# Stick breaking's queries in one product with the tokens stationary, two strips a head pair, and another order at the block's end

## The chip, the cores and the metric

The kernel runs on all 8 cores of one Trainium2 chip, in two dies of four cores. Each core computes 128 of the 1024 output tokens. The metric is the device time of the slowest core in microseconds, the median of several executions. One execution was also profiled; its trace is of core 7, the slowest. Times in the text are counted from the start of that core's span.

## The reference

A trunk of two layers on x of shape (1, 1024, 1024) in float32: native sparse attention with a SwiGLU, then stick-breaking attention with a SwiGLU, RMSNorms ahead of each, a last RMSNorm. The change touches the stick-breaking layer, its output projection and the start of the last SwiGLU:

```python
q, k, v = jnp.split(h @ w_in, 3, axis=-1)        # 16 heads of 64; q * HEAD_DIM ** -0.5
z = jnp.einsum('bhqd,bhkd->bhqk', qc, k)
log_1m_beta = jnp.where(before, -jax.nn.softplus(z), 0.0)
suffix = lax.cumsum(log_1m_beta, axis=3, reverse=True) - log_1m_beta
a = jnp.where(before, jnp.exp(-jax.nn.softplus(-z) + suffix), 0.0)
o = jnp.einsum('bhqk,bhkd->bqhd', a, v)          # then o @ w_out, residual
h = h + (silu(y @ w1) * (y @ w3)) @ w2           # y = rmsnorm(h); D_FF = 2816
```

The weights of a distant key are a product of many factors below one. The kernel computes only the last 320 tokens for each core (RECENT) and sets a flag if some product has not died out to below 1.2e-38; only then does a second, full path run (`If` in build_trunk, L4138).

## The kernel before, in words

All of the stage that matters here is in recent_stick_and_tail (from L3386). Features lie on the partitions, tokens along the free dimension. Every product is made of three: both factors are split into a high part (fp32r) and a low part, and high x high, high x low and low x high are summed in PSUM.

**Strips.** A strip is 128 columns of the 1024 x 1024 weight for keys, values or queries, loaded as 512 KB. SP loads it into one of two W buffers (Strips.load, L320), as soon as the low split two strips before is done. ACT casts it to WHI (split_high, L326), DVE subtracts for WLO (split_low, L331), PE multiplies it: 24 matmuls (8 k-tiles x 3) with the strip stationary and 320 tokens moving (L144); for queries 128 tokens move. A head pair takes three strips: keys, values, queries. There are 8 pairs, 24 strips.

**A pair.** ACT casts keys to k1 in four copies (L3543), DVE makes their low part klo (L3709). Queries go to q1 in the same way (L3561, L3718). PE: scores of a head, two matmuls (L3910, L3911). ACT: two sigmoids, keep and beta (L3570, L3574). POOL masks both (L3684). DVE: a scan over 320 for the running product (L3743), times beta (L3749), end flag (L3750). PE turns values and both heads' weights, three transposes each (L3926), DVE copies each out of PSUM (L3733); PE forms values x weights, three matmuls a head, which the trace lists as x6 (L3938), DVE drains them to own_mix (L3758).

**Order.** Each engine's list is written out by hand. PE in pair j: strip (j+1, keys), products of pair j-1's second head, scores of head 0, turn of the values, strip (j+1, values), scores of head 1, turn, strip (j+1, queries), products of head 0, turn. DVE in pair j: queries' low part, split, drain, copy, weights of head 0, keys' low part, split, copy, weights of head 1, split, copy.

**Tail.** The output projection and the SwiGLU are 74 pieces of 512 KB (TAIL, L3170): 8 "out", 44 "up", 22 "down". SP loads each into a ring of PREFETCHED = 19 slots, the first 19 beside the last 19 strips, from then on one for each low split. Each piece has a split into one of SPLITS = 4 buffers (piece_high L3591, piece_low L3771) and six matmuls of 512 columns (L3965). OUT_WHEN (L3383) says between which steps of pair 7 the "out" pieces stand. add_h adds the residual H (L3976); keep_h (L3777) copies the sum out of PSUM, then comes the turn, the gain, high and low part of y, and the first "up" piece.

**End.** SP stores both halves of the output and waits for them inside the block (L3521); then the flag is read and the branch taken.

Of the kernel before, what the change touches and what calls it, by code (L numbers as in the profile page):

```python
# [3381 lines left out]
PREFETCHED = 19  # L3382
OUT_WHEN = ((0, 1), (2,), (3,), (4,), (5,), (6,))  # L3383


def recent_stick_and_tail(nc, m, tag, span, norm, w_in, tail_w, final_gain, out):  # L3386
# [16 lines left out]
    q1 = put("q1", [P, 2, P], F32R)  # L3403
    at = put("at", [P, 2, nt, P])
    beta = put("beta", [P, 2, nt * P])
# [3 lines left out]
    assert o <= m.big + 6 * t  # L3409
    mix_hi = m.at(f"lmixhi{tag}", m.big + 6 * t, [P, KT, P], F32R)  # L3410
    mix_lo = m.at(f"lmixlo{tag}", m.big + 7 * t, [P, KT, P], F32R)
    splits_at = [m.big + 8 * t, m.big + 10 * t, m.st, m.st + 2 * t]
# [7 lines left out]
    flat = m.at(f"lflat{tag}", m.big + 12 * t, [P, 7, 2, HALF])  # L3420
    ring = [strided[:, 2 * i:2 * i + 2, 0:HALF] for i in range(12)] + [flat[:, i] for i in range(7)]
# [10 lines left out]
    def feature_block(first, k0, k1_):  # L3432
# [5 lines left out]
    (k_hi, k_done, k_free, q_hi, q_done, v_done, z_ready, kept_ready, kept_cut, beta_ready, beta_cut, scanned, a_ready, turned,  # L3438
     kept, values, drained, one, ended, counted, flagged, pool_begun) = sems(
        nc, f"s{tag}", "khigh", "kdone", "kfree", "qhigh", "qdone", "vdone", "zready", "keepready", "keepcut", "betaready",  # L3440
# [4 lines left out]
     silu, hidden, hid_turned, hid_high, hid_low, finished, stored) = sems(  # L3445
        nc, f"t{tag}", "high", "low", "taken", "gainin", "mixhigh", "mixlow", "hkept", "rooted", "scaled",
        "yturned", "ykept", "yhigh", "ylow", "silu", "hidden", "hidturned", "hidhigh", "hidlow", "finished", "stored")
# [13 lines left out]
    def strip_out(s):  # L3461

        return m.PS[:, s % 3, :]
# [7 lines left out]
    def turn_psum(j, which):  # L3471
        return m.PS[:, END_BANK_TURN + turn_index(j, which) % 2, 0:nt * P]

# [9 lines left out]
    def strip_index(j, which):  # L3483
        return 3 * j + which

    def strip_columns(which):
        return LAST if which == 2 else span

    def source(j, which):
        return strip_of(w_in, (1, 2, 0)[which] * PAIRS + j)  # L3490
# [8 lines left out]
    with nc.Block() as block:  # L3499
        @block.sync  # L3500
        def _(sp):
# [18 lines left out]
            sp.wait_ge(stored, 32)  # L3520

        @block.scalar
        def _(act):
            def split(j, which):
                s = strip_index(j, which)
                if j < PAIRS:
                    st.split_high(act, s, s % 2, s // 2 + 1)

            def strip_ready(j, which):
                s = strip_index(j, which)  # L3530
                act.wait_ge(st.multiplied, s + 3)
                return strip_out(s)
# [22 lines left out]
            def queries_high(j):  # L3555
                q = strip_ready(j, 2)
                if j:

                    act.wait_ge(z_ready, 2 * j)
                for h in range(2):  # L3560
                    last = nc.scalar.activation(q1[own(h), h, :], q[own(h), 0:P], ACT.Copy, scale=QSCALE)  # L3561
                last.then_inc(q_hi, 1)

            def sigmoids(j, h):
                i = 2 * j + h

                act.wait_ge(z_ready, i + 1)
                if i >= 2:
                    act.wait_ge(scanned, i - 1)
                nc.scalar.activation(keep[:, i % 2, 0:n], z_psum(i), ACT.Sigmoid, scale=-1.0).then_inc(kept_ready, 1)  # L3570
                if i >= 2:

                    act.wait_ge(turned, turn_index(j - 1, h + 1) + 1)
                nc.scalar.activation(beta[:, i % 2, 0:n], z_psum(i), ACT.Sigmoid).then_inc(beta_ready, 1)  # L3574
# [6 lines left out]
            def piece_high(i):  # L3581
                act.wait_ge(loaded[i % PREFETCHED], 16 * (i // PREFETCHED + 1))

                if i in (2, 3):
                    act.wait_ge(st.low, 3 * PAIRS + 2)
                if i == 3:
                    act.wait_ge(st.multiplied, 3 * PAIRS + 2)
                if i >= SPLITS:

                    act.wait_ge(taken, i - SPLITS + 1)  # L3590
                nc.scalar.copy(whi[i % SPLITS][:], ring[i % PREFETCHED]).then_inc(high, 1)  # L3591
# [39 lines left out]
            norm.high_parts(act, lambda which: split(0, which))  # L3631
            keys_high(0)
            split(0, 2)
            values_kept(0)
            split(1, 0)
            for j in range(PAIRS):
                queries_high(j)
                split(j + 1, 1)
                sigmoids(j, 0)
                keys_high(j + 1)  # L3640
                split(j + 1, 2)
                values_kept(j + 1)
                sigmoids(j, 1)
                split(j + 2, 0)
                if j >= 2:
                    mix_high_part(j - 2)
                if j == PAIRS - 2:
                    piece_high(0)
                    piece_high(1)
            piece_high(2)  # L3650
            piece_high(3)
            mix_high_part(PAIRS - 2)
            piece_high(4)
            piece_high(5)
            mix_high_part(PAIRS - 1)
            for i in range(6, last_out + 4):
                piece_high(i)
            root_table()
            for k in range(2):
                act.wait_ge(h_kept, k + 1)  # L3660
                squares_of(0, k, h[:, k, :])
                if k == 0:
                    first_half_mean(0)
                y_high_part(k)
            root(0)
            tasks = tasks_of(gate, keep_hidden)
            for i in range(last_out + 4, len(TAIL)):
# [12 lines left out]
        def _(pool):  # L3680
# [6 lines left out]
            for i in range(HEADS):  # L3687
# [5 lines left out]
                cut(beta[:, i % 2, 0:P], 0.0, beta_cut)  # L3693

        @block.vector
        def _(dve):
            def split(j, which):
                s = strip_index(j, which)
                if j < PAIRS:
                    st.split_low(dve, s, s % 2)  # L3700

            def keys_low(j):
# [4 lines left out]
                z = strip_out(strip_index(j, 0))  # L3707
# [5 lines left out]
            def queries_low(j):  # L3713

                dve.wait_ge(q_hi, j + 1)
                q = strip_out(strip_index(j, 2))
                for h in range(2):
                    last = nc.vector.scalar_tensor_tensor(  # L3718
                        out=q1[other(h), h, :], in0=q[own(h), 0:P], scalar=QSCALE, in1=q1[own(h), h, :].bitcast(F32),
                        op0=ALU.mult, op1=ALU.subtract)  # L3720
                last.then_inc(q_done, 1)
# [13 lines left out]
            def weights(j, h):  # L3735
# [12 lines left out]
                b = beta[:, i % 2, 0:n]  # L3748
# [18 lines left out]
            def piece_low(i):  # L3767
                dve.wait_ge(high, i + 1)
                if i == 3:
                    dve.wait_ge(st.multiplied, 3 * PAIRS + 2)  # L3770
                nc.vector.tensor_tensor(wlo[i % SPLITS][:], ring[i % PREFETCHED], whi[i % SPLITS][:].bitcast(F32),  # L3771
                                        ALU.subtract).then_inc(low, 1)

            def keep_h(k):

                dve.wait_ge(taken, last_out + 1)
# [35 lines left out]
            norm.scale_and_low_parts(dve, lambda which: split(0, which))  # L3812
# [5 lines left out]
            split(0, 2)  # L3818
            split(1, 0)
            for j in range(PAIRS):  # L3820
                queries_low(j)
                split(j + 1, 1)
# [3 lines left out]
                weights(j, 0)  # L3826
                keys_low(j + 1)
                split(j + 1, 2)
                keep_turned(j, 1)
                weights(j, 1)  # L3830
                split(j + 2, 0)
                if j >= 2:
                    mix_low_part(j - 2)
                if j == PAIRS - 1:
                    piece_low(2)
                keep_turned(j, 2)
                if j == PAIRS - 2:
                    piece_low(0)
                    piece_low(1)
            piece_low(3)  # L3840
            mix_low_part(PAIRS - 2)
            piece_low(4)
            drain(PAIRS - 1)
            piece_low(5)
            mix_low_part(PAIRS - 1)
            for i in range(6, last_out + 3):
                piece_low(i)
            for k in range(2):
                keep_h(k)
            for k in range(2):  # L3850
                y_kept_part(k)
            for k in range(2):
                y_low_part(k)
            inverse_root(0)
# [9 lines left out]
            for i in range(last_out + 3, len(TAIL)):  # L3864
# [14 lines left out]
        def _(pe):  # L3879
            def strip(j, which):  # L3880
                if j >= PAIRS:
                    return
                s = strip_index(j, which)
                if j and which == 0:

                    pe.wait_ge(k_done, j)
                if j and which == 1:

                    pe.wait_ge(v_done, j)
                if j and which == 2:  # L3890

                    pe.wait_ge(q_done, j)
                if which == 2:
                    cols = LAST
                else:
                    cols = span
                pe.wait_ge(st.low, s + 3)
                strip_products(nc, strip_out(s), m.WHI[:, s % 2], m.WLO[:, s % 2], m.XH, m.XL, KT,
                               cols).then_inc(st.multiplied, 1)

            def scores(j, h):
                i = 2 * j + h
                if h == 0:

                    pe.wait_ge(k_done, j + 1)
                    pe.wait_ge(q_done, j + 1)
# [299 lines left out]
```

## Time and profile before

| what | us |
|---|---|
| median of 3 runs (1051.3 to 1059.09) | 1052.37 |
| the profiled execution | 1057.17 |
| its span on core 7 (cores: 1042.7 to 1055.1) | 1055.1 |
| busy: PE, DVE, ACT, POOL | 942.7, 659.7, 546.6, 183.0 |

The span is from the first to the last instruction of the slowest core; the execution's own time is 2.1 us more. PE is a matmul's busy time, PEclk the clock granted to it, 1.00 being 2.4 GHz and 0.50 1.2 GHz. A waiting engine isn't busy. "L3771" is a line of the kernel; a tile's name in the rows ends in r for this path (lbetar).

### The profile page before, as it was taken

What the parts mean: (1) busy time and instruction counts of PE and PEld (TensorE: products, weight loads), DVE (VectorE), ACT (ScalarE), POOL (GpSimd) and SP (SyncE); (2) the same over time, 40 slices, a digit from 0 to 9 for tenths busy, and PEclk for the clock granted to TensorE, in tenths of its full rate; (3) what the DMA queues carried; (4) which work ended last, traced back from release to release, by engine and by line L of the source; (5) the groups of instructions that cost most, each with busy time, mean ns of one, the idle gap of its engine ahead of it and who ended that gap; (6) DMA issues with size and microseconds to landing.
All of it is one profiled execution on the core that took longest, in us unless ns stands there. A gap on an engine that the chain in (4) does not pass through costs nothing. (4 is left out here: it accounts for less than half of the span.)

```text
span 1055.1 us, 15192 instructions; the slowest of 8 cores (1042.7 to 1055.1 us)
## 1 busy us (share of the span) xinstructions
PE 942.7 (89%) x5736; PEld 855.3 (81%) x5736; DVE 659.7 (63%) x1013; ACT 546.6 (52%) x920; POOL 183.0 (17%) x215
## 2 busy tenths in 40 slices
PE   4999999958889898986689999999968999689996
PEld 3878888958788797976689999999968889468885
DVE  5653622666979898874354545444555777478775
ACT  7343421546787877764444333333455555267664
POOL 4400000054765757420000000000000000000000
PEclk9999999967999999998889999999988999698887
DMA  8212231310000000003234444443425875269960
GB/s 240 49 60 92 68 108 40 111 26 2 1 8 2 8 2 1 2 1 120 80 100 160 141 149 151 147 154 140 136 85 156 226 233 165 77 191 307 319 223 22
DMA packets 40428, 113.44 MB, mean 108 GB/s; under 512 B 5652, under 2 KB 6200, under 8 KB 40352
## 3 DMA queue, kind: packets, MB, share of 16 engines
q1 hardware_dynamic: 39280, 110.74, 33.2%
q0 software_dynamic: 1072, 1.69, 0.6%
q8 instruction: 47, 0.77, 0.3%
q14 instruction: 29, 0.24, 0.1%
HBM read 111.89 MB, written 0.52 MB: 107 GB/s over the span
## 5 line engine op out<-in xcount | busy, mean ns | idle before, releaser
L144 PE MATMUL PS<-XH,WHI 128*128 128x320 f32 (+3 forms) x872 | 278.9, 338 | 45.5 <-DVE WLO L331 30.0
L144 PE MATMUL PS<-XL,WHI 128*128 128x320 f32 (+3 forms) x872 | 273.7, 332 | 0.0
L144 PE MATMUL PS<-XH,WLO 128*128 128x320 f32 (+3 forms) x872 | 273.3, 331 | 0.0
L326 ACT CAST WHI<-W 128x1024 fp32r<-128x1024 f32 (+1 forms) x129 | 132.7, 1029 | 178.8 <-PE PS L144 149.4
L144 PEld LDWEIGHTS PS<-XH,WHI 128*128 128x128 f32 (+1 forms) x872 | 167.8, 193 | 60.0 <-issue 22.5
L331 DVE TENSOR_TENSOR WLO<-W,WHI 128x1024 fp32r<-128x1024 f32 (+1 forms) x129 | 156.6, 1214 | 95.4 <-ACT WHI L326 94.9
L144 PEld LDWEIGHTS PS<-XL,WHI 128*128 128x128 f32 (+1 forms) x872 | 168.6, 193 | 8.9
L144 PEld LDWEIGHTS PS<-XH,WLO 128*128 128x128 f32 (+1 forms) x872 | 168.4, 193 | 8.9
L2399 ACT CAST rppr<-PS 128x384 fp32r<-128x384 f32 (+2 forms) x160 | 74.7, 485 | 36.3 <-PE PS L2755 34.2
L2622 DVE TENSOR_TENSOR rppr<-PS,rppr 128x384 fp32r<-128x384 f32 (+2 forms) x160 | 84.4, 557 | 13.8 <-ACT rppr L2399 13.0
L2610 DVE TENSOR_REDUCE rnmr<-PS 128x1 f32<-128x640 f32 (+3 forms) x80 | 76.7, 959 | 11.3 <-PE PS L2744 10.4
L3684 POOL TENSOR_SCALAR_AFFINE_SELECT lkeepr<-lkeepr 128x128 f32<-128x128 f32 x16 | 4.7, 293 | 430.5 <-ACT lkeepr L3570 430.5
L2755 PE MATMUL PS<-ident,rtr 128*128 128x128 f32 x388 | 66.6, 283 | 10.8 <-DVE rppr L2622 8.0
L2388 ACT ACTIVATE rtr<-PS,rnmr 128x640 f32<-128x640 f32 (+3 forms) x64 | 58.3, 910 | 18.3 <-DVE rnmr L2610 17.6
L2452 POOL TENSOR_SCALAR rtr<-rtr,rrecr,gates 128x640 f32<-128x640 f32 (+2 forms) x52 | 52.0, 1000 | 64.1 <-DVE rrecr L2615 54.7
L2755 PEld LDWEIGHTS PS<-ident,rtr 128*128 128x128 f32 x388 | 44.0, 144 | 17.0 <-DVE rppr L2622 13.3
L144 PE MATMUL PS<-mhfr,WHI 128*128 128x320 f32 x176 | 54.6, 310 | 0.2 <-DVE WLO L331 0.2
L144 PE MATMUL PS<-mhfr,WLO 128*128 128x320 f32 x176 | 54.4, 309 | 0.0
L144 PE MATMUL PS<-mlfr,WHI 128*128 128x320 f32 x176 | 54.4, 309 | 0.0
L2026 DVE TENSOR_TENSOR proj<-PS,frstdr 128x1024 f32<-128x1024 f32 x12 | 14.6, 1224 | 61.2 <-PE PS L144 57.6
L2816 PE MATMUL PS<-rppr,rvsr 128*128 128x256 f32 x288 | 51.8, 303 | 0.7 <-DVE rppr L2622 0.7
L2737 PE MATMUL PS<-rkar,rqr 128*128 128x384 f32 (+2 forms) x160 | 46.8, 376 | 6.3 <-DMA rqr<-qext 3.6
(288 smaller groups left out, 1721.5 us busy)
## 6 DMA issues: line engine op xcount, KB each, us to landing
W<-w SPq DMA_DIRECT2D x60, 512.0 KB, 3.3
lstridedr<-tail_w SPq DMA_DIRECT2D x48, 512.0 KB, 9.0
lflatr<-tail_w SPq DMA_DIRECT2D x26, 512.0 KB, 11.6
W<-sb_in SPq DMA_DIRECT2D x24, 512.0 KB, 4.3
W<-nsa_in SPq DMA_DIRECT2D x20, 512.0 KB, 3.8
H<-x SPq DMA_DIRECT2D x8, 512.0 KB, 12.3
W<-cmp_strips SPq DMA_DIRECT2D x8, 512.0 KB, 3.6
W<-nsa_out SPq DMA_DIRECT2D x8, 512.0 KB, 3.9
```

The costliest lines, as they stand in the source:

```text
L144: last = nc.tensor.matmul(out[:, span.psum(part)], w[:, k, :], x[:, k, part], start=(k == 0 and w is whi and x is xh), stop=(k == n - 1 an ...
L326: self.nc.scalar.copy(self.m.WHI[:, slot, 0:n, 0:cols], self.m.W32[:, slot, 0:n, 0:cols]).then_inc(self.high, 1)
L331: self.nc.vector.tensor_tensor(self.m.WLO[:, slot, 0:n, 0:cols], self.m.W32[:, slot, 0:n, 0:cols], self.m.WHI[:, slot, 0:n, 0:cols].bitcas ...
L2026: nc.vector.tensor_tensor(m.proj[:, job[1], :], psum, rstd[:], ALU.mult).then_inc(st.drained, 1)
L2388: nc.scalar.activation(buf.probs(v)[:, 0:n], score_psum(v), ACT.Exp, bias=buf.nm[:, slot:slot + 1], accum_out=buf.sum[:, slot:slot + 1]).t ...
L2399: nc.scalar.copy(buf.pp[:, p % 2, 0, t0 - a:t1 - a, (v % 2) * P:(v % 2) * P + P], turn_psum(("unit", v, k))[:, 0:(t1 - t0) * P].rearrange( ...
L2452: nc.gpsimd.tensor_scalar(t, t, buf.rec[:, slot:slot + 1], gate, ALU.mult, ALU.mult).then_inc(scaled, 1)
L2610: nc.vector.tensor_reduce(buf.nm[:, slot:slot + 1], score_psum(v), AX.X, ALU.max, negate=True).then_inc(maxed, 1)
L2622: nc.vector.tensor_tensor(buf.pp[:, p % 2, 1, t0 - a:t1 - a, cols], turn_psum(("unit", v, k))[:, 0:(t1 - t0) * P].rearrange("p (t n) -> p ...
L2737: nc.tensor.matmul(out[:, c0:c1], first, buf.ka[:, b, a * P + c0:a * P + c1], start=True, stop=False)
L2755: last = nc.tensor.transpose(turn_psum(key)[:, (t - t0) * P:(t - t0 + 1) * P], buf.probs(v)[:, (t - a) * P:(t - a + 1) * P], m.ident[:])
L2816: last = nc.tensor.matmul(out, lhs, rhs, start=start, stop=(closes and n == len(todo) - 1))
```

## The change

- The 8 query strips go. Queries of all heads are one product, made between the first pair's strips and the loop: the 128 tokens are stationary, the weight moves in 8 k-tiles of 128 rows x 1024 columns (a new input, sb_queries). Result: tokens on partitions, two PSUM banks; ACT copies them with the scale, PE turns them back (8 transposes), ACT and DVE make q1's high and low parts for all heads.
- A pair has two strips. In PE's order both heads' scores stand together, and the products of a pair move into the next one; beta has three slots.
- Pieces are loaded beside strips 2 to 14, the ring has 13 slots, the split buffers are 6. Splits of pieces 0 to 3 stand in the loop from pair 3 on.
- At the block's end: pieces 0 and 1 ahead of pair 7's scores, pieces 2 and 3 among its products, 4 to 7 by halves of the output columns, so that the first half can be kept while the second is computed.
- The wait for the stored output moves behind the branch.

```diff
-PREFETCHED = 19
-OUT_WHEN = ((0, 1), (2,), (3,), (4,), (5,), (6,))
+PREFETCHED = 13
@@ sync
-                st.load(sp, s, s % 2, source(*divmod(s, 3)))
-                if s >= 3 * PAIRS - PREFETCHED:
-                    piece(s - 3 * PAIRS + PREFETCHED)
+                st.load(sp, s, s % 2, source(s))
+                if 2 <= s < 2 + PREFETCHED:
+                    piece(s - 2)
...
-            sp.wait_ge(stored, 32)
@@ scalar
+            def queries_kept():
+                act.wait_ge(st.multiplied, 2 + KT + 2)
+                for half in range(2):
+                    nc.scalar.activation(q_tok[:, half, :], query_psum(half), ACT.Copy, scale=QSCALE).then_inc(q_kept, 1)
+            def queries_high():
+                for half in range(2):
+                    act.wait_ge(q_turned, half + 1)
+                    for h in range(2):
+                        last = nc.scalar.copy(q1[own(h), h, 4 * half:4 * half + 4, :],
+                                              query_turned_psum(half)[own(h)].rearrange("p (j n) -> p j n", n=P))
+                    last.then_inc(q_hi, 1)
...
+            queries_kept()
+            queries_high()
+            for j in range(PAIRS - 1):
+                split(strip_index(j + 1, 1))
                 sigmoids(j, 0)
+                sigmoids(j, 1)
                 keys_high(j + 1)
+                split(strip_index(j + 2, 0))
+                values_kept(j + 1) if j + 1 < PAIRS - 1 else None
...
@@ vector
+            queries_low()
+            for j in range(PAIRS - 1):
+                if j:
+                    keep_turned(j - 1, 1)
+                    keep_turned(j - 1, 2)
+                split(strip_index(j + 1, 1))
                 if j:
                     drain(j - 1)
                 keep_turned(j, 0)
                 weights(j, 0)
+                weights(j, 1)
                 keys_low(j + 1)
+                split(strip_index(j + 2, 0))
                 if j >= 2:
                     mix_low_part(j - 2)
+                if j >= 3:
+                    piece_low(j - 3)
...
+            for i in range(6, 10):
                 piece_low(i)
+            keep_h(0)
+            keep_h(1)
@@ tensor
+            def queries():
+                for k in range(KT):
+                    pe.wait_ge(st.low, 2 + k + 3)
+                    for n_, (x, w) in enumerate(((m.XH, m.WHI), (m.XH, m.WLO), (m.XL, m.WHI))):
+                        for half in range(2):
+                            last = nc.tensor.matmul(query_psum(half), x[:, k, LAST.all],
+                                                    w[:, k % 2, 4 * half:4 * half + 4, :].rearrange("p k n -> p (k n)"),
+                                                    start=(k == 0 and n_ == 0), stop=(k == KT - 1 and n_ == 2))
+                    last.then_inc(st.multiplied, 1)
...
+            queries()
             for j in range(PAIRS - 1):
                 strip(j + 1, 0)
-                if j:
+                if not j:
+                    turn_queries()
+                else:
+                    products(j - 1, 0)
                     products(j - 1, 1)
                 scores(j, 0)
+                scores(j, 1)
                 turn(j, 0)
+                if j == PAIRS - 2:
+                    pe.wait_ge(v_done, j + 1)
+                    pe.wait_ge(k_done, j + 2)
+                    for i in range(2):
+                        piece_products(i).then_inc(taken, 1)
+                    turn(j, 1)
+                    scores(j + 1, 0)
+                    scores(j + 1, 1)
+                    strip(j + 1, 1)
+                    turn(j, 2)
+                else:
+                    strip(j + 1, 1)
+                    turn(j, 1)
+                    turn(j, 2)
             j = PAIRS - 1
+            products(j - 1, 0)
+            piece_products(2).then_inc(taken, 1)
             products(j - 1, 1)
+            for which in range(3):
+                turn(j, which)
+            piece_products(3).then_inc(taken, 1)
             products(j, 0)
             products(j, 1)
             add_h()
+            for half in range(2):
+                for i in range(4, last_out + 1):
+                    last = piece_products(i, (half,))
...
@@ build_trunk, behind the branch
+    nc.sync.wait_ge(stored, 32)
```

## Rows read from the trace of the kernel before

**Rows 1.** Busy time by stretch: PE, PEld, DVE, ACT, POOL, then PEclk, DMA share, GB/s.

```profile
900.00:950.00 50.00, 38.26 (x155) 29.35 (x156) 31.13 (x46) 24.26 (x35) 1.12 (x4) 0.82 0.46 144
```

**Rows 2.** The chain that ended last, in order: start us, us, what.

```profile
783.98 8.20 PE PS L144 x45
...
795.88 9.62 PE PS L144 x48
805.50 0.15 PE PS L3910
...
819.28 0.34 PE PS L3910
...
820.44 3.52 PE PS L144 x24
...
824.93 2.73 PE PS L144 x24
827.66 0.80 PE PS L3938 x6
...
889.15 0.34 PE PS L3910
...
898.80 3.58 issue
...
914.52 2.93 PE PS L3965 x6
...
923.94 1.59 PE PS L3965 x6
...
934.51 0.70 DVE lstridedr L3777
...
938.14 6.96 PE PS L3965 x29
```

**Rows 3.** DVE in order of time in pair 1: start, us, what.

```profile
820.48 0.56 DVE L3733 COPY lvtokr<-PS 128x384 f32<-128x384 f32 x1 [0.56 <-PE PS L3926]
820.99 0.91 DVE L3743 TENSOR_TENSOR_SCAN lprodr<-lkeepr 128x320 f32<-128x320 f32 x1
...
822.41 0.98 DVE L3709 TENSOR_TENSOR lklor<-PS,lk1r 64x320 fp32r<-64x320 f32 x2
823.42 1.23 DVE L331 TENSOR_TENSOR WLO<-W,WHI 128x1024 fp32r<-128x1024 f32 x1
```

**Rows 4.** ACT in order of time in the same pair.

```profile
820.00 0.44 ACT L3570 ACTIVATE lkeepr<-PS 128x320 f32<-128x320 f32 x1 [4.59 <-PE PS L3911]
...
820.65 1.71 ACT L3543 CAST lk1r<-PS 64x320 fp32r<-64x320 f32 x4
822.27 1.04 ACT L326 CAST WHI<-W 128x1024 fp32r<-128x1024 f32 x1
```

**Rows 5.** The W loads of 826 to 866 us (8 of them, each with a piece behind).

```profile
DMA to landing us min/median/max: 4.2/5.0/5.7
```

**Rows 6.** Busy time by stretch in the tail, columns as in rows 1.

```profile
950.00:1020.00 70.00, 70.00 (x274) 57.14 (x274) 56.55 (x52) 48.20 (x52) 0.00 (x0) 0.81 0.99 316
1020.00:1044.00 24.00, 24.00 (x119) 20.88 (x118) 17.29 (x17) 15.06 (x18) 0.00 (x0) 0.81 0.01 4
```

**Rows 7.** PE alone by stretches of 2 us: busy, PEclk, DMA share, GB/s.

```profile
242.00:244.00 2.00, 1.27 (x6) 0.50 0.00 0
...
802.00:804.00 2.00, 2.00 (x9) 0.50 0.32 116
804.00:806.00 2.00, 2.00 (x13) 1.00 0.98 242
...
926.00:928.00 2.00, 0.32 (x3) 1.00 0.00 0
```

**Rows 8.** DVE group from PSUM, nearest in shape to the queries' low parts.

```profile
L3808 DVE TENSOR_TENSOR lstridedrr<-PS,lstridedrr 128x512 fp32r<-128x512 f32 x5 | 3.5, 691 | 4.2 <-ACT lstridedrr L3627 4.2
```

**Rows 9.** SP's waits in the last 10 us: us in total, times, longest.

```profile
SPq L3499 <- DMA out<-lstridedr: 1.7, 1, 1.7
```

More of the change, by code:

```diff
@@ L3630, in _ @@
             norm.root(act)
-            norm.high_parts(act, lambda which: split(0, which))
+            norm.high_parts(act, split)
             keys_high(0)
-            split(0, 2)
+            split(2)
             values_kept(0)
[L3635 to L3638, printed above, removed]
+            for s in range(3, 2 + KT):
+                split(s)
+            split(strip_index(1, 0))
+            queries_kept()
+            queries_high()
@@ L3658, in _ @@
+            piece_high(6)
+            mix_high_part(j)
+            piece_high(7)
             root_table()
[L3659 to L3664, printed above, removed]
+            piece_high(8)
+            piece_high(9)
+            y_high_part(0)
+            y_high_part(1)
+            piece_high(10)
+            squares_of(0, 0, h[:, 0, :])
@@ L3711, in keys_low, with queries_low @@
                 last.then_inc(k_done, 1)
[L3713 to L3721, printed above, removed]
+            def queries_low():
+                for half in range(2):
+                    dve.wait_ge(q_hi, half + 1)
+                    for h in range(2):
+                        q = query_turned_psum(half)[own(h)].rearrange("p (j n) -> p j n", n=P)
+                        last = nc.vector.tensor_tensor(q1[other(h), h, 4 * half:4 * half + 4, :], q,
+                                                       q1[own(h), h, 4 * half:4 * half + 4, :].bitcast(F32), ALU.subtract)
+                    last.then_inc(q_done, 1)
             def keep_turned(j, which):
@@ L3811, in _ @@
             dve.sem_inc(st.low, 2)
-            norm.scale_and_low_parts(dve, lambda which: split(0, which))
+            norm.scale_and_low_parts(dve, split)
             nc.vector.memset(prod[:, 0:1], 1.0).then_inc(one, 1)
@@ L3863, in _ @@
             tasks = tasks_of(product, keep_hidden)
[L3864 removed]
+            for i in range(13, len(TAIL)):
                 piece_low(i)
@@ L3880, in strip, with turn_queries @@
             def strip(j, which):
[L3881 to L3896, printed above, removed]
-                pe.wait_ge(st.low, s + 3)
-                strip_products(nc, strip_out(s), m.WHI[:, s % 2], m.WLO[:, s % 2], m.XH, m.XL, KT,
-                               cols).then_inc(st.multiplied, 1)
+                s, slot = strip_index(j, which), strip_index(j, which) % 2
+                pair, kind = divmod(2 * j + which - 3, 2)
+                if pair >= 0:
+                    pe.wait_ge((k_done, v_done)[kind], pair + 1)
+                pe.wait_ge(st.low, s + 3)
+                strip_products(nc, strip_out(j, which), m.WHI[:, slot], m.WLO[:, slot], m.XH, m.XL, KT,
+                               span).then_inc(st.multiplied, 1)
+            def queries():
[7 more added lines that the diff above has]
+                    last.then_inc(st.multiplied, 1)
+            def turn_queries():
+                for half in range(2):
+                    pe.wait_ge(q_kept, half + 1)
+                    for c in range(4):
+                        last = nc.tensor.transpose(query_turned_psum(half)[:, c * P:(c + 1) * P],
+                                                   q_tok[:, half, c * P:(c + 1) * P], m.ident[:])
+                    last.then_inc(q_turned, 1)
             def scores(j, h):
@@ L4066, in _ @@
                     pe.wait_ge(hid_low, c + 1)
-                piece_products(i)
+                if i == len(TAIL) - 1:
+                    for half in range(2):
+                        piece_products(i, (half,)).then_inc(finished, 1)
+                else:
+                    piece_products(i).then_inc(taken, 1)
                 if i - 3 in last_up:
```

252 lines of the change are left out of this document (113 added, 139 removed).

## The prediction

> **What bounds the kernel now.** I read the busy time by stretch first, then the chain that ended last, then the hand-offs of one pair, then loads and clock. The stick-breaking stage and what follows it are the only places that the change touches. From 900 to 950 TensorE is busy only 38.3 of 50 us, at a mean granted clock of 0.82 [rows 1]; from 950 to 1020 all 70, at 0.81 [rows 6]. So there are a loose end of the block and a full tail; the pair loop ahead of them shows in the chain.
>
> The chain of waits says the same. I name a head pair by the moment at which its first score matmul (L3910) starts. These are 805.5, 819.3 and 889.15 for pairs 0, 1 and 6, so pairs 1 to 5 take (889.15 - 819.28) / 5 = 13.97 us each, and inside them every step is PE: nothing waits. One pair holds two strips of 24 matmuls over 320 columns at 3.52, the query strip at 2.73 (128 columns), value products at 0.80 each [rows 2]. Pair 7 starts late, after 3.58 us in which PE stood, and the first "up" piece starts at 938.14, 49.0 us after pair 6's scores. Only about 32 us of that is PE's own work at full speed (two pairs' remainders, eight output pieces at about 1.3, the turns); the rest is hand-offs and half clock, as in the piece of 2.93 for six matmuls against 1.59 elsewhere [rows 2].
>
> **Part 1: the query strips leave the pairs, and DVE takes over.** Gone per pair: 2.73 and about 0.1 of switching. Left on PE: 2 x 3.52, products 1.6, scores 1.3, three turns 0.9, together 10.8 us. But the strip of pair j+2 is now wanted right after the turns of pair j, and its low part stands on DVE behind both heads' weights. Counted from the scores of pair j (steps of [rows 3] and [rows 4]):
> - both score pairs 1.27, the turn of the values modelled to end 0.55 later, so DVE starts the copy at 1.85 (before: 820.48, scores of one head only ahead of it);
> - copy, scan: the scan follows the copy's start by 0.51, at 2.36; scan to next step of one head 1.42, and 1.5 between two heads, since the second scan waits for the first one's end flag: 2.36 + 1.5 + 1.42 = 5.3;
> - keys' low parts 0.98 with hand-over 1.01: 6.3; the low split 1.23: 7.55. ACT is not late: its sigmoids start at 0.8, the keys' four casts end at 3.8, the high split at 4.75.
> - PE starts that strip at 7.6 + 3.52 + two products 1.6 = 12.7: the next scores.
>
> So a pair takes 12.7, not 10.8; PE stands some 1.9 us in each. The bound moves from PE to the chain PE, DVE, PE. The piece splits that DVE takes from pair 3 on (1.2) come behind the strip's split and end at about 8.9, the next pair's split at 11.1, ahead of 12.7: nothing. Pairs 1 to 5: 5 x (13.97 - 12.7) = **6.3 us gained**. Bounds: 5 x 3.17 = 15.9 (if only PE bound) and 5 x 0.9 = 4.5 (0.4 more per pair for hand-offs that I don't see).
>
> **Part 2: the query product of its own.** On PE it is 8 tiles of six 512-column matmuls: a tile is 1.3 us at 2.4 GHz and 2.6 at 1.2 GHz (a piece's six matmuls: 1.59 and 2.93 with their tail of 0.3 [rows 2]). PE alone would be 10.3. But each tile wants 512 KB of weights of its own, through two W buffers, and a load starts only when the low split two strips before is done. With a piece queued behind each W, a W load lands 4.2 to 5.7 us after issue, median 5.0 [rows 5]; plus high split 1.04 and low split 1.23 with hand-overs 0.1, two strips take 5.0 + 2.4 = 7.4 us. All of these were hidden in the 13.97 of a pair; here nothing covers them. The first two tiles start at 795.9 and 797.1, as the strips do today [rows 2]. W4 (the load of strip or tile number 4, counted from 0), issued at 795.9, is split by 802.2; W5 by about 805.9 (one more transfer ahead of it); then 3.7 per strip: W9 at 820.7, W10 (keys of pair 1) at 824.2, W11 at 827.9. The bytes alone bound it from below: 8 W and 8 pieces of 0.524 MB, 8.4 MB at the 316 GB/s of the full queue [rows 6], 26.5 us: W11 not landed ahead of about 823. From above: the landing of 5.7 gives W10 at 826.
>
> The clock: PE stands from 792.2 to 795.9 [rows 2] and then has 0.50 (1.2 GHz) up to about 804, though it has no gap; from 242 to 244, where it is busy in bursts (1.27 of 2 us), it has 0.50 as well, while a gap of nearly 2 us at 926 left it at 1.00, 2.4 GHz [rows 7]. Bursts of 2.6 in every 3.7 are like the former: I take half clock up to 6 us into the strip at 824.2. That strip ends at 830.3 (827.8 at full clock).
>
> The Trainium skill, page "TensorE: Matmul & The Clock Gate", section "HAM oscillation — how this bites in real kernels", says that where a k-tile's matmuls are shorter than the wait for the next tile's weights, the clock falls back at each tile. By that rule this product is slow throughout, as the sum takes it; by the gap at 926 it would be 2.5 us cheaper.
>
> Then come steps that no pair had: eight transposes (1.0, begun at 830.3), ACT's four copies of 64x512, DVE's four subtractions (0.69 each by the nearest row, 128x512 [rows 8]). Scores of pair 0 wait for the first half: 0.5 + 1.1 + 1.4 = 3.2 us after the strip, 833.5. DVE's second half delays the split for strip (1,1), and the sigmoid's table load now stands behind ACT's last split: from here the chain of Part 1 again, with 13.3 instead of 12.7. Pair 1 starts at 846.8, **27.5 us later** than 819.28. Bounds: +21 (landing 4.2, full clock) and +34 (landing 5.7, half clock until strip (1,1) is through).
>
> **Part 3: the end of the block.** From the scores of pair 6: PE goes through the first turn (1.6), then waits for the keys of pair 7, which DVE has at 6.3: 4.7 us idle, which again brings half clock (after the 3.58 at 898.8 six output matmuls took 2.93 [rows 2]). Two pieces, a turn and pair 7's scores at half, then strip (7,1), the latter mostly at full: 17.7. Turn, products, piece 2, turns of pair 7, piece 3, products: 25.4; H into the sum 1.8: 27.2. Pieces 4 to 7 by halves: DVE has their low parts at 24.6, 27.3, 28.8 and 30.0, behind drains and copies, so the first half ends at 30.7 and the second, 12 matmuls at 0.213 (512 columns at 2.4 GHz), at 33.3. DVE has the splits of pieces 8 and 9 ahead of keep_h(0), which ends at 33.1; keep_h(1) starts at 33.3, and from there to the first "up" piece it is 2.9 us as today (934.51 + 0.70 to 938.14 [rows 2]): 36.2. Today 49.0: **12.8 us gained**; 16.5 if the clock stays at 1.00; 9 if half clock lasts until pair 7's products. What is late next is DVE (four splits between pair 7's weights and keep_h).
>
> **Part 4: tail and store.** Ring 19 to 13, split buffers 4 to 6: about 4 pieces less are ahead when the tail starts. A piece takes PE 1.58 (6 x 0.213 / 0.81); DMA brings 316 GB/s, one in 1.66, at share 0.99 [rows 6]. In the kernel before, nothing is loaded any more from 1020 on, while PE goes on to 1044 [rows 6]: some 20 us of cover. Of that 4 x 1.66 = 6.6 go, 13 are left: **0**; if the cover were gone, each piece would cost the 0.08 by which DMA is slower. PE had no gap in the tail, so two more split buffers give nothing. The wait for the output's store leaves the block: the 1.7 us that SP waited there [rows 9] now lies beside the closing barrier and the flag's branch: **1.7 gained**, 0 to 2.1. The third beta slot, wider memset and changed banks cost nothing that anyone waits for.
>
> **Sum:** +27.5 - 6.3 - 12.8 - 1.7 = +6.7 us. The profiled execution took 1057.2 (span 1055.1), the median is 1052.4; on the median that is **1059** (I say 1058.5).
>
> **Rivals.**
> - *The loads keep up.* W lands in about 4 and the clock comes back between tiles: Part 2 costs 21, the end gives 16: 21 - 6.3 - 16 - 1.7 = -3, **1049**. For it: the shortest landing, 4.2, and the gap at 926. Against: a piece rides behind each W.
> - *Only PE bounds the pairs.* If DVE's chain had slack, 15.9 instead of 6.3; with the first rival 21 - 15.9 - 16 - 1.7 = -12.6: **1040**, faster. Against it: each step of the chain has its row [rows 3, 4].
> - *The small ring starves the tail.* Place: pieces 26 and on; it decides once a load takes over 1.85 us a piece (283 GB/s) for the whole tail, since 48 loads x 0.27 eat the 13 us of cover. At 2.0 it costs 48 x 0.42 - 13 = 7 more: **1066**, slower. For it: DMA share 0.99; against: PE's 70 of 70 us beside that share [rows 6].
> - *Half clock lasts.* With a gap of 1.9 in each pair the clock stays at 1.2 GHz through pair 0 and the end: +6 and +4: **1068**, slower. Against: 1.00 across the gap at 926; at half clock a pair has no gap, and so ends it.
>
> **Chances.** Forecast 0.47, loads keep up 0.2, only PE bounds (with or without) 0.1, starved tail 0.08, clock 0.15. About 1% (10.5 us) is what a measurement can tell from no change. Over 1% faster (below 1042): 0.1; within: 0.62; over 1% slower (above 1063): 0.28, of which a part is the forecast's own upper edge. Range 1045 to 1069.
>
> **What would show it.** Right: a stretch of some 28 us with PE busy about 70% and W loads landing near 5 us; then pairs of 12.7 with a PE idle of 1.9 before each first strip, released by DVE's low split; no idle inside the tail; SP's last wait beside the branch. Wrong: pairs at 10.8, or landings under 4 in the query stage, make it faster; idle in the tail that ends on a load, or 0.50 past the second pair, slower.

## The result, and the profile after

The changed kernel takes 1064.28 us (median of 4 runs, 1064.03 to 1066.62) against 1052.66 of the kernel before beside it (4 runs): ratio **1.0104**, 95% interval 1.0067 to 1.0141, so slower by 1.0%, some 11 us. The profiled execution took 1064.09. Some executions of every kernel ran several per cent longer, on one die or both and at a lower granted clock; the medians and ratios below leave them out.

Where the time went shows best on two cores. The table has the milestones of core 7 (the core of the rows of before) and of core 0, each from that core's own chain or order of TensorE's work, in us from the span's start.

```
                              before 7  after 7   before 0  after 0
first score matmul, pair 0     805.3     838.6     804.5     834.8
the same, pair 1               819.2     852.7     818.3     848.9
the same, pair 6               889.1     917.5     888.2     913.6
first "up" piece               938.1     952.8     937.3     949.0
end of the last tail matmul   1044.8    1052.1    1035.8    1048.3
```

Core 0: +30.6 up to pair 1, -5.2 over pairs 1 to 5, -13.7 from pair 6 to "up", +0.8 in the tail: +12.5, near the 11 of the medians. Over all eight cores the first term runs from +25.6 to +34.1 (mean 29.7), the second is -5.1 or -5.2 on each, the third -13.1 to -13.7 on seven of them. So the query stage loses more than is won behind it; two experiments below show that the pairs, too, give back less than they could. First the chain that ended last in the changed kernel, core 7, its start and length in us, as [rows 2]:

```profile
797.06 1.23 DVE WLO L331
798.32 5.09 DMA W<-sb_queries
803.43 1.05 ACT WHI L326
804.50 1.24 DVE WLO L331
805.76 5.04 DMA W<-sb_queries
...
813.16 5.34 DMA W<-sb_queries
...
820.86 5.66 DMA W<-sb_in
826.54 1.05 ACT WHI L326
827.62 1.24 DVE WLO L331
828.90 6.47 PE PS L144 x24
...
841.70 5.10 PE PS L144 x24
847.58 3.76 PE PS L144 x24
```

The reader is to see a round trip: a load, its high split on ACT, its low split on DVE, and only then the next load into that W buffer. It comes four times in a row, 5.09 + 1.05 + 1.24 with hand-overs is 7.4 us for two tiles, and no PE work is in the chain from 798.32 until the strip at 828.90. The landing times of the W loads issued from 798 to 830 (core 7) say the same, to set beside [rows 5]:

```profile
DMA to landing us min/median/max: 4.0/5.3/7.1
```

Busy time by stretch, columns as in [rows 1]. The query stage is in the first row, the pairs in the second, the block's end in the third and the tail, to set beside [rows 6], in the fourth:

```profile
800.00:850.00 50.00, 36.50 (x130) 28.15 (x130) 20.16 (x25) 18.36 (x26) 1.11 (x4) 0.69 0.72 216
850.00:900.00 50.00, 43.10 (x282) 38.28 (x281) 32.92 (x62) 23.84 (x49) 4.49 (x16) 1.00 0.27 87
900.00:950.00 50.00, 42.94 (x248) 35.44 (x247) 33.37 (x60) 20.49 (x39) 4.04 (x12) 0.97 0.30 93
950.00:1000.00 50.00, 47.02 (x208) 36.36 (x208) 43.05 (x45) 37.00 (x45) 0.00 (x0) 1.00 0.95 292
```

The pair from 852.8 on, in the chain, to set beside [rows 3]:

```profile
852.79 0.34 PE PS L3947
...
855.16 0.95 DVE lprodr L3761
...
856.82 0.84 DVE lprodr L3761
...
858.63 0.49 DVE lklor L3728
859.13 0.03 issue
859.16 1.24 DVE WLO L331
860.39 0.14 issue
860.53 3.76 PE PS L144 x24
864.29 1.45 PE PS L3977 x12
865.74 0.34 PE PS L3947
```

Where all was PE before, the chain now goes through both heads' weights, the keys' low parts and the strip's split on DVE, before PE gets its strip: from 852.79 (the pair's first score matmul) to 865.74 (the next pair's), 12.95 us a pair.

### The profile page after: what moved, and what is told of

It is laid out like the page before. It is cut to its first block and busy times, and to the rows that moved or that the text cites. A ratio compares the mean times of both kernels' runs of the same rounds, so it can differ in the third digit from the quotient of the medians.

```text
span 1060.6 us, 14886 instructions; the slowest of 8 cores (1053.9 to 1061.8 us)
## 1 busy us (share of the span) xinstructions
PE 929.5 (88%) x5600; PEld 834.6 (79%) x5600; DVE 655.9 (62%) x1001; ACT 543.4 (51%) x910; POOL 184.6 (17%) x215
## 5 line engine op out<-in xcount | busy, mean ns | idle before, releaser
L144 PE MATMUL PS<-XH,WHI 128*128 128x320 f32 (+2 forms) x808 | 261.7, 343 | 50.4 <-DVE WLO L331 35.4
L144 PE MATMUL PS<-XL,WHI 128*128 128x320 f32 (+2 forms) x808 | 256.5, 337 | 0.0
L144 PE MATMUL PS<-XH,WLO 128*128 128x320 f32 (+2 forms) x808 | 255.7, 336 | 0.0
L144 PEld LDWEIGHTS PS<-XH,WHI 128*128 128x128 f32 (+1 forms) x808 | 155.7, 194 | 67.1 <-issue 33.4
L144 PEld LDWEIGHTS PS<-XL,WHI 128*128 128x128 f32 (+1 forms) x808 | 156.6, 194 | 8.9
L144 PEld LDWEIGHTS PS<-XH,WLO 128*128 128x128 f32 (+1 forms) x808 | 156.5, 194 | 8.8
L2452 POOL TENSOR_SCALAR rtr<-rtr,rrecr,gates 128x640 f32<-128x640 f32 (+2 forms) x52 | 52.1, 1002 | 64.2 <-DVE rrecr L2615 54.9
## 6 DMA issues: line engine op xcount, KB each, us to landing
lstridedr<-tail_w SPq DMA_DIRECT2D x69, 512.0 KB, 10.5
```

Of the source, the lines that this page charges most:

```text
L144: last = nc.tensor.matmul(out[:, span.psum(part)], w[:, k, :], x[:, k, part], start=(k == 0 and w is whi and x is xh), stop=(k == n - 1 an ...
L2452: nc.gpsimd.tensor_scalar(t, t, buf.rec[:, slot:slot + 1], gate, ALU.mult, ALU.mult).then_inc(scaled, 1)
```

## The experiments

Ratios are against the kernel before on the same chip. The first four kernels shared one chip (before: 1053.35 us). What they win over the change is the difference of two ratios times 1053 us, and the change's own ratio, 1.0104, comes from another chip; by the two intervals such a gain is good to some 4 us. Only `e11_warm` changes what is computed: it adds matmuls whose result nothing reads.

**e1_pieces_later** takes the output pieces' loads from behind the query tiles' loads and puts them beside the pairs'.

```diff
-                if 2 <= s < 2 + PREFETCHED:
-                    piece(s - 2)
+                if 10 <= s < 10 + PREFETCHED:
+                    piece(s - 10)
```

> The kernel after, with the first 13 pieces loaded beside strips 10 to 22 instead of 2 to 14, so that no piece rides behind a query tile's weights. Theory (the query product waits for loads through two W buffers, and a piece behind each load makes it land in 5.1 us): the loads land in about 4.0, two tiles take 6.4 instead of 7.5 us, the eight loads from tile 2 to strip 11 save 4 to 5 us, 1064 becomes about 1060. Rival (half clock of TensorE sets the pace of the tiles): a tile's six matmuls still take 2.6 us at 1.2 GHz, no change, 1064.

Measured: 1057.69 us, ratio 1.0050 (1.0031 to 1.0069), so 5.7 us better than the change as it was. The W loads issued from 798 to 830 on core 7, the stretch and core of 5.3 above, landed in these times:

```profile
DMA to landing us min/median/max: 3.6/4.5/5.0
```

On all eight cores the medians of these landings are 3.7 to 4.5 us, where the change has 5.1 to 5.7. On core 0 pair 1 starts 59.2 us after the stage's first strip instead of 66.2. Of these 7.0 us, 5.4 lie in the four loads of the chain (3.88, 3.45, 3.60 and 4.45 against 3.49, 5.85, 5.14 and 6.35), and 1.5 in strip (1, keys) behind them, which is at full clock here. The chain of the change, core 0:

```profile
826.23 5.33 PE PS L144 x24
```

and of e1, core 0:

```profile
820.45 3.78 PE PS L144 x24
```

So the piece that rides behind each W is worth some 6 us of the loss, and the pace of the tiles is set by the loads.

**e2_tiles_ahead** loads the eight query tiles at the block's start into ring slots that stand empty there, and splits them from the ring; the cut:

```diff
+            for k in range(KT):
+                sp.dma_start(ring[5 + k], w_queries[k].rearrange("p (a n) -> p a n", a=2)).then_inc(loaded[5 + k], 16)
...
+                if 2 <= s < 2 + KT:
+                    act.wait_ge(loaded[5 + s - 2], 16)
+                    act.wait_ge(st.multiplied, s + 1)
+                    nc.scalar.copy(halves(m.WHI, s), ring[5 + s - 2]).then_inc(st.high, 1)
```

> The kernel after, with the eight query tiles loaded at the block's start into eight free slots of the piece ring instead of one by one through the two W buffers; the strips of pair 1 are loaded while they are used, the pieces of those slots later. Theory (two buffers, not bandwidth, bind): a tile takes 2.0 to 2.6 us, set by its splits and by PE at half clock, instead of 3.75; with strip 10's load hidden the scores of pair 0 start 12 us earlier, 1064 becomes about 1052. Rival (the bytes bind: 4.2 MB at 316 GB/s are 13 us that have to be paid in any order): at most 5 us, 1059 or above.

Measured: 1054.73, ratio 1.0013 (0.9999 to 1.0027), 9.6 us better than the change. From first strip to pair 1 core 0 now takes 50.9 us (before 36.8, after 66.2): half of the extra goes when no tile's load has to wait for a W buffer. This edit also leaves no piece behind a tile's load, so its gain is not to be added to e1's. It fell short of 12. The burst slows itself: from 775 to 800 on core 4 the four W loads in it took 4.4 to 14.3 us to land (median 10.2), the query tiles 10.9 and the pieces behind them 15.6 (medians). That this is what is missing was not tested here; e6 below holds the burst back.

**e3_split_ahead** moves the split of the next pair's key strip ahead of the weights on DVE, and of the sigmoids on ACT.

```diff
@@ vector
                 split(strip_index(j + 1, 1))
+                split(strip_index(j + 2, 0))
...
                 weights(j, 0)
                 weights(j, 1)
                 keys_low(j + 1)
-                split(strip_index(j + 2, 0))
```

> The kernel after, with the split of strip (j+2, keys) ahead of pair j's weights on ACT and DVE instead of behind them. Theory (the chain scores, values' copy, two weights, keys' low part, split, strip sets the pair): the split leaves the chain, PE loses its 1.7 us idle in each pair, pairs 1 to 5 take 10.9 to 11.3 instead of 12.95 us, 1064 becomes about 1053. Rival (the weights themselves are late for their turns, so the wait moves there): 12.3 or more, 1060 or above.

Measured: 1056.1, ratio 1.0027 (1.0011 to 1.0042), 8.1 us better than the change, where 11 were expected. Pairs 1 to 5 take 11.0 us each on core 0 (847.1 to 902.1), and on every core 9.8 us less together; the chain that ended last (core 3) is PE again:

```profile
865.43 0.48 PE PS L3965 x3
865.91 3.52 PE PS L144 x24
869.42 0.65 PE PS L3965 x6
870.08 3.52 PE PS L144 x24
873.60 1.46 PE PS L3977 x12
875.05 0.34 PE PS L3947
```

The DVE chain was the bound of the pairs, and it was one of order, not of DVE's amount of work.

**e4_both** is e2 and e3 together.

> Both edits: tiles loaded ahead and the split ahead of the weights. Theory: the gains are in different stretches and add, -12 and -11: about 1041, below the 1052.7 of the kernel before by 1%. Rival (pieces are now loaded in a shorter loop and the tail's loads run late): more than 1047, with ACT waits on loads in the loop or the tail.

Measured: 1044.2, ratio **0.9913** (0.9893 to 0.9934). It beats both kernels; the two gains add up within what the intervals allow (9.6 + 8.1 against 20).

The next four went to another chip (before: 1059.2), on which the granted clock of the tail, from 960 to 1040, was 0.82 to 0.87 on every core in e5. **e5_four_slots** takes the number of split buffers in the tail back to four; **e6_hold** is e4 with the ring's loads held until the first two W have landed:

```diff
+            sp.wait_ge(st.loaded[0], 16)
+            sp.wait_ge(st.loaded[1], 16)
             for k in range(KT):
```

> The kernel after with 4 split buffers for the tail's pieces instead of 6, so 17 pieces of lookahead instead of 19. Theory (the tail is bound by TensorE, with loads that keep up): a loss of 0 to 2 us, at the pieces where ACT waits for a product, about 1065. Rival (the tail is held by how far loads and splits run ahead, the starved tail of the prediction): two pieces less of cover show as more than 4 us.

> The kernel e4_both, with the eight tiles' loads held back until the first two strips have landed. Theory (they shared the queue with W0 and W1 and pushed the first product on core 7 from 783.9 to 786.9): the first strips start 2 to 3 us earlier on the slow cores, 1044 becomes about 1042. Rival: the tiles now land late for the query product, no change or slower.

Each is left with two executions, e5 with 1074.1 and 1076.6, e6 with 1049.7 and 1050.8: too few for a ratio. e6's stand at 0.992 of the kernel before, as e4 did at 0.991, so the 2 us that were expected of it do not show. e5's stand at 1.015, some 5 us above the change's 1.0104 from the first chip; e12 below looks where that may lie. In e5's trace PE was full in the tail, at clock 0.84 (busy time by stretch, core 6):

```profile
960.00:1040.00 80.00, 79.72 (x317) 64.82 (x316) 64.99 (x62) 55.49 (x59) 0.00 (x0) 0.84 0.96 304
```

**e7_fill** is e6 with strip (1, values) between the queries' turn and pair 0's scores, under the copies that PE waits for there; ACT and DVE split that strip ahead of the queries' copies.

```diff
                 if not j:
                     turn_queries()
+                    strip(j + 1, 1)
```

> e6_hold with strip (1, values) between the turn of the queries and pair 0's scores on PE, its split ahead of the queries' copies. Theory (TensorE stands 2.3 us there for ACT's and DVE's copies, and again for the split): the strip fills the gap, 3 to 4 us less than e6_hold. Rival: the copies' chain is longer than the strip, less than 1.5.

Measured: 1049.9, ratio 0.9918 (0.9887 to 0.9948), no better than e4's on its chip. From first strip to pair 1 it takes 51.1 us on core 0 and 51.0 on core 5, in e6 52.7 and 51.4: 0.4 to 1.6 us for a strip of 3.5 that is out of the way, since PE then waits 1.9 for pair 0's weights instead. Expected were 3 to 4 us; the rival, that the copies take longer than the strip, fits better.

**e8_end** is e7 with a new order at the block's end: strip (7, values) right after pair 6's first turn, pieces 0 and 1 behind pair 7's scores; besides, piece 3 goes ahead of the turns of pair 7's weights, and one copy on DVE (keep_turned of pair 6) ahead of pair 7's weights.

```diff
+                    strip(j + 1, 1)
                     pe.wait_ge(v_done, j + 1)
                     pe.wait_ge(k_done, j + 2)
-                    for i in range(2):
-                        piece_products(i).then_inc(taken, 1)
                     turn(j, 1)
                     scores(j + 1, 0)
                     scores(j + 1, 1)
-                    strip(j + 1, 1)
                     turn(j, 2)
+                    for i in range(2):
+                        piece_products(i).then_inc(taken, 1)
...
-            for which in range(3):
-                turn(j, which)
+            turn(j, 0)
             piece_products(3).then_inc(taken, 1)
+            turn(j, 1)
+            turn(j, 2)
```

> e7_fill with the block's end so ordered that PE multiplies strip (7, values) right after pair 6's first turn instead of standing 4.6 us for the keys of pair 7, the pieces 0 and 1 behind pair 7's scores and piece 3 ahead of its weights' turns. Theory (the wait of 4.6 us before piece 0 is on the path that sets the end): 3 to 5 us less than e7_fill. Rival (DVE's splits of pieces 4 to 9 and keep_h set the first up piece, as the schedule of the prediction had it): less than 1 us.

Measured: 1044.04, ratio **0.9854** (0.9822 to 0.9886), the best of all. Pair 6's scores to the first "up" piece: 30.1 us on core 0 instead of 35.7 in e7.

The last four shared a third chip. Its cores 2 and 3 took some 30 us longer than the others in every kernel, so these have no ratios, and I compare cores 4 to 7. **e10_after_again** is the changed kernel itself. **e11_warm** gives PE six matmuls of 320 columns more after each query tile:

```diff
                     last.then_inc(st.multiplied, 1)
+                    for _ in range(6):
+                        nc.tensor.matmul(m.PS[:, END_BANK_TURN, 0:n], m.XH[:, k, LAST.all], m.XH[:, k, span.all],
+                                         start=True, stop=True)
```

> The kernel after once more, on the chip of the three runs beside it, so that they have it as their measure. Expected 1.01 of the kernel before, as first measured. If this chip gives all cores 0.81 in the tail, the before's tail is some 7 us longer on every core and the ratio stays within 1.007 and 1.014.

> The kernel after with six more matmuls of 320 columns behind each query tile, into a PSUM bank whose content nobody uses: work that is added only to keep TensorE busy while it waits for the next tile's weights. Theory (half clock through the query product and into the strips of pair 1 costs 2.5 us by the prediction, 4 by the trace of after): the clock is back at 1.00 before strip (1, keys), which takes 3.8 instead of 6.5 us, and the time falls by 2 to 4 us. Rival (the loads alone set the stage): the tiles start at the same times, less than 1 us is gained.

Measured, from the stage's first strip to pair 1: e10 65.0, 62.7, 62.6, 64.5 us on cores 4 to 7, e11 64.1, 64.2, 63.5, 65.9. Of 32 query tiles 17 started at full clock (two matmuls in 0.74 or less) in e10, 24 in e11, and nothing was won; nearly every tile still waits for its split. PE's timeline in e11, core 5 (start, length, instruction, the idle time before it and its releaser):

```profile
808.09 0.73 PE L3925 MATMUL PS<-WHI,XH 128*128 128x512 f32 x2 [2.90 <-DVE WLO L331]
...
814.31 0.74 PE L3925 MATMUL PS<-WHI,XH 128*128 128x512 f32 x2 [1.10 <-DVE WLO L331]
...
818.42 0.72 PE L3925 MATMUL PS<-WHI,XH 128*128 128x512 f32 x2 [1.57 <-DVE WLO L331]
```

The clock of the tiles is not what costs. What it costs on the strip behind them this pair can't tell, as that strip ran in 3.8 to 4.2 us on those cores of e10 already, and in e11 in 3.8 on three and 5.3 on core 7; e1 against the change has 1.5 us for it on core 0.

**e9_end_only** is the changed kernel with e8's new end alone, **e12_four_slots_again** repeats e5.

> The kernel after with e8_end's order at the block's end alone. Theory (TensorE's wait of 4.6 us for pair 7's keys is on the path): from pair 6's scores to the first up piece 30 instead of 35.4 us, the time falls by 5. Rival (it was hidden behind DVE's splits): less than 1 us.

> e5_four_slots once more, beside the kernel after on the same chip. Theory (the tail is not short of loads): within 2 us of the kernel after. Rival (starved tail): more than 4 us above it.

Measured: e9 takes 30.1 us from pair 6's scores to "up" on cores 4 and 5 alike, e10 35.7 and 35.6. e9's tail is some 1.2 us longer ("up" to the last matmul: 101.3 to 102.2 on cores 4 to 7 against 100.6 to 100.7), but at another clock, 0.94 against 0.97 from 950 to 1040 on each of these cores, so that this can't be put down to the order. The chain that ended last, e10, core 5:

```profile
912.86 4.59 issue
917.45 4.62 PE PS L4000 x12
```

and e9, core 5:

```profile
914.03 3.52 PE PS L144 x24
917.55 1.08 issue
918.63 0.52 PE PS L3965 x3
919.15 0.15 PE PS L3947
...
920.80 2.77 PE PS L4000 x12
```

The strip stands in PE's wait, 1.08 is left of 4.59, and the same twelve matmuls take 2.77 instead of 4.62, since the clock doesn't fall. That is 5.4 us for an order alone. e12: pair 6 to "up" takes 37.7 to 38.3 us on cores 4 to 7 where e10 has 35.6 to 35.8. In its chain (core 4) the splits of the first two "up" pieces (1.06 on ACT, 1.23 and 1.14 on DVE) stand between the output pieces and keep_h, since with four buffers they wait for ones that the output pieces free. "Up" to the last matmul takes 100.0, 99.8, 102.5 and 102.2, which goes with the clock of 1.00, 0.98, 0.94 and 0.93 from 950 to 1040. So the two more split buffers are worth some 2.3 us at the block's end, more than the 2 that were expected of them in all, and nothing that shows in the tail.

## Why the prediction was right, and where it was off

The forecast was +6.7 us, 1058.5, within 1045 to 1069. Measured: 1064.28. It is slower, as forecast, and inside the range, but 5.8 us above the forecast and just past the 1% within which that put it. The case that happened is the forecast's own: the query stage paced by its loads, and pairs bound by DVE. No term missed by much in the mean of the cores: Part 2 lost 2.2 more than forecast, the pairs won 1.2 less, the store 1.1 less, the tail lost 0.8 that was put at nothing, and the block's end won 0.5 more. Point by point:

- **Part 1, pairs.** Forecast 12.7 a pair, a gain of 6.3. Measured 12.95, 5.1 to 5.2. PE's idle time ahead of the strips of pairs 1 to 5, forecast as 1.9 a pair, is 8.6 us on core 0, from 850 to 913, in the groups by line:

```profile
L144 PE MATMUL PS<-XH,WHI 128*128 128x320 f32 x80 | 25.5, 318 | 8.6 <-DVE WLO L331 8.6
```

  e3 shows the cause by removing it. The forecast called this chain the new bound of a pair, and it is.
- **Part 2, the query stage.** This is the term that was mis-sized most. Forecast +27.5; measured +29.7 in the mean of the cores, from +25.6 (core 4) to +34.1 (core 6), +33.5 on core 7. On core 7 the 6.0 us more come from: 2.4 since the first query tile starts at 798.34, not 795.9 (the whole stage stands 1.5 later there, and its strips take a little longer); 2.3 since strip (1, keys) then follows in 30.6 instead of 28.3, with landings of 5.3 and not 5.0; 0.4 more in that strip at half clock (6.47); and 0.9 in pair 0, whose strip (1, values) took 5.10 us where the forecast had full clock. The steps between, from the strip's end at 835.36 to the scores at 838.58, are 3.2 as forecast. I took the median of loads that had a whole pair between them; here they come as fast as the buffers allow, and the queue is fuller (DMA share 0.88 from 798 to 830, against 0.78 from 826 to 866 before, the stretch of [rows 5]).
- **The clock in it.** Forecast half clock throughout. The trace shows both levels in one stage, after waits that hardly differ. PE alone by stretches, as [rows 7], core 7:

```profile
806.00:808.00 2.00, 1.43 (x6) 1.00 1.07 257
...
817.00:819.00 2.00, 2.00 (x5) 0.50 1.04 286
```

  The tiles of these two rows had waited 1.95 and 1.66:

```profile
805.78 0.73 PE L3925 MATMUL PS<-WHI,XH 128*128 128x512 f32 x2 [1.95 <-DVE WLO L331]
...
816.79 1.22 PE L3925 MATMUL PS<-WHI,XH 128*128 128x512 f32 x2 [1.66 <-DVE WLO L331]
```

  The Trainium skill, page "TensorE: Matmul & The Clock Gate", section "HAM oscillation — how this bites in real kernels", has the clock fall back at each k-tile where the matmuls are shorter than the wait for the next weights. The trace agrees in part only: the tile at 809.02 works 1.66 us and is followed by 2.50 of waiting, and yet the next one begins at full clock and falls within it. And the tile at 816.79, at half clock, works 2.92 and is followed by 1.17: it is outside that rule, so "slow throughout" did not follow from it. For the tiles the clock didn't matter: at 1.7 or 2.9 us in 3.75, the loads set the pace at either clock, and e11 shows that. On the strip behind them it does count, as e1 shows.
- **Part 3, the block's end.** Forecast 36.2 from pair 6 to "up", a gain of 12.8; measured 35.3, 13.7 (10.1 on core 3, where the kernel before had clock 1.00 from 910 to 935 and took 45.8). PE's wait was forecast as 4.7 and is 4.59, with half clock behind it (twelve matmuls in 4.42, at 923.98), as the forecast's sum takes it. The chain after, core 7:

```profile
919.38 4.59 issue
923.98 4.42 PE PS L4000 x12
...
929.89 3.71 PE PS L144 x24
...
942.51 1.23 DVE lwlo5r L3789
...
945.07 1.15 DVE lwlo1r L3789
```

  "What is late next is DVE" names only half of it. DVE's splits do stand in the chain from 942.5 to 946.2, but e8 and e9 took 5.4 us out with DVE's work left as it was (only one copy changed place): PE's wait ahead of pair 7 and the clock that it cost were the larger part. The same splits are still in the chain there.
- **Part 4, tail and store.** Forecast 0 and -1.7. The tail is +0.8 on core 0 (98.5 to 99.3), both at clock 1.00. On core 7 it is 7.4 shorter, but that is the clock, 0.81 in [rows 6] and 1.00 after, and no merit of the change: cores 0 to 5 of the execution before had 1.00, and the changed kernel had 0.82 on e10's core 0 (950 to 1050), with a tail of 107.4. From the last matmul to the span's end is 10.5 before and 9.9 after on core 0: the store's wait gave 0.6 of the 1.7; what takes the rest no row shows. The store is 1.1 us of the miss and the tail 0.8. "Two more split buffers give nothing" holds for the tail, but e12 shows 2.3 us for them at the block's end, inside the gain of Part 3.
- **The sum.** On core 0: +30.6 - 5.2 - 13.7 + 0.8 - 0.6 = +11.9, the difference of its spans (1058.2 and 1046.3). On core 7 it is +6.7, the very number forecast, by luck: 6.0 too little in Part 2, 1.2 in the pairs and 1.1 at the store, less the 0.9 of the block's end, against the 7.4 of the clock in the tail.

The rivals. *The loads keep up* fell: they land in 5.3 (and at 4.5, in e1, the change is still not faster). *Only PE bounds the pairs* fell with 12.95. *The small ring starves the tail* fell: between 950 and 1000 PE is busy 47.02 of 50 us, with DMA at 0.95, and its short stops there end on DVE's low splits, which stand behind ACT's casts; on core 0 of before it was 68.2 of 70 from 950 to 1020. The loads did come nearer: they end at about 1045 on core 7 (ACT waited 0.2 to 1.0 us for eight of them from 1020 on, PE hardly at all), 7 us ahead of the last matmul's end, where some 24 were before [rows 6]. *Half clock lasts* fell: 1.00 from 850 to 900.

## What to carry to other kernels

Work whose loads were hidden loses that cover when it becomes a stage of its own: before you move it, count the round trip through its buffers (load, splits, free again), not PE's time, and load it ahead into whatever stands empty (9.6 us here). Where a long chain of small steps and the next product's split share an engine, the split goes first (8.1 us). Where PE must wait, put ready work there, which saves the wait and the clock behind it (5.4 us); it gives little where another wait takes its place (0.4 to 1.6 us in e7).

## What the hardware showed that was not expected

- The clock in the tail differed from core to core and from chip to chip for one and the same kernel: 0.81 on cores 6 and 7 and 1.00 on cores 0 to 5 of one execution before (950 to 1020); for the changed kernel 1.00 on all cores in its first run (950 to 1000), 0.82 on core 0 and 0.97 on core 4 in e10 (950 to 1050). No run shows what sets it. From "up" to the last matmul it is 106.7 us (core 7 before) against 98.5 (core 0 before). One core's row ([rows 6]) is not the kernel's: at 1.00 PE had short stops in the same 70 us (68.2 busy on core 0), at 0.81 none.
- A load of 512 KB landed in 4.5 us (median, core 7) with no piece behind it, in 5.3 with a piece behind each, in 10 to 15 (medians) in a burst of 17, while the queue moved 314 GB/s (e2, core 4, 790 to 800).
- Six matmuls of 512 columns after waits of 1.66 to 1.95 us ran at 1.2 GHz or at 2.4 GHz within one stage; the wait alone didn't decide it.
